# Even attention loop: six transposes in two banks with one copy, and one fed stretch in a step

### What does this kernel compute?

```python
def diff_attend(q, k, v, lam):
    s = jnp.einsum('bqhmd,bkhmd->bhmqk', q, k).astype(jnp.float32) * (A_QK ** -0.5)
    p = jax.nn.softmax(s, axis=-1)
    a = p[:, :, 0] - lam * p[:, :, 1]
    return jnp.einsum('bhqk,bkhd->bqhd', a, v.astype(jnp.float32))

def short_conv(b, c, u, w):
    z = c * u
    y = lax.conv_general_dilated(z, w.reshape(CONV_W, 1, BRANCH_W).astype(z.dtype),
                                 window_strides=(1,), padding='SAME',
                                 dimension_numbers=('NWC', 'WIO', 'NWC'),
                                 feature_group_count=BRANCH_W)
    return b * y
...
    mod_c = (silu_cc @ w_mod[l] + b_mod[l])[None, None, :]
```

### What does the change do?

In a step the order on TensorE becomes: both scores; on even steps from 6 on the values of the pair that began six steps ago; on the odd steps 8j+3 a modulation, on 8j+5 its rows' transposition; all fed pieces in one stretch (3, 5, 3, 5 in four steps where 3, 3, 4, 6 were); and then all transposes of step s-3. For 768 keys these go into banks 4 and 5 together, opened as a pair, so that whatever is next opened in bank 5 waits for the copy out of the pair. ScalarE makes one copy of 768 columns of them, at the head of the next step.

```diff
@@ -448,17 +448,16 @@
                 for t in range(n) for hh in range(2)]
         PAIR_STEPS = 2 * (LT + ST)
         keys_of = lambda s: S + L if EVEN[s][0] else L
-        parts_of = lambda s: (0, 4) if EVEN[s][0] else (0,)
-
-        FEED_E = ((2, 1), (2, 1), (2, 2), (3, 3))
+
+        FEED_E = ((2, 1), (3, 2), (2, 1), (3, 2))
 
         GRANULE_STEPS = 8
-        MOD_AFTER = {GRANULE_STEPS * j + 2: mod for j, mod in EVEN_MODS.items()}
+        MOD_AFTER = {GRANULE_STEPS * j + 3: mod for j, mod in EVEN_MODS.items()}
         TURN_AFTER = {step + 2: mod for step, mod in MOD_AFTER.items() if mod[1] < 4}
 
         def even_units(s):
 
-            in_step, rest = divmod(s - 5, GRANULE_STEPS)
+            in_step, rest = divmod(s - 6, GRANULE_STEPS)
             known = in_step + 1 if in_step in EVEN_MODS or in_step < 0 else in_step + 2
             return min(fed["e"][2 * s - 1] + ROOM, UNITS[SLIM[0]][0] + 4 * known + 3)
 
@@ -1054,19 +1053,18 @@
                         mm = pe.matmul(acc[:, c0:c1], q, k[:, c0:c1], start=True, stop=True)
                     fills_bank(mm, key)
 
-            def turn_even(s, c):
+            def turn_even(s):
                 pe.wait_ge(sig("e_p"), s + 1)
-                key = ("e", "T", s, c)
-                acc = open_bank(key, 4)
-                for kt in range(c, min(keys_of(s) // P, c + 4)):
-                    mm = pe.transpose(acc[:, P * (kt - c):P * (kt - c) + P], map_place(s, 0)[:, P * kt:P * kt + P], ident)
+                key = ("e", "T", s)
+                acc = open_two(key, 4) if EVEN[s][0] else open_bank(key, 4)
+                for kt in range(keys_of(s) // P):
+                    mm = pe.transpose(acc[:, P * kt:P * kt + P], map_place(s, 0)[:, P * kt:P * kt + P], ident)
                 fills_bank(mm, key)
 
             def values_even(d):
                 pr, n = EVEN[2 * d][1], keys_of(2 * d) // P
                 for hh in range(2):
-                    for c in parts_of(2 * d):
-                        consumed(pe, ("e", "T", 2 * d + hh, c))
+                    consumed(pe, ("e", "T", 2 * d + hh))
                 if d == 0:
                     for i in range(ST + LT):
                         consumed(pe, ("e_v", i))
@@ -1082,33 +1080,30 @@
             pieces, n = (piece for chunk in SLIM for piece in slim(chunk)), len(EVEN)
             for s in range(n):
                 score_even(s)
-                if s >= 3:
-                    turn_even(s - 3, 0)
-                if s >= 5 and s % 2:
-                    values_even((s - 5) // 2)
-                feed("e", pieces, FEED_E[s % 4][0])
-                if s >= 3 and EVEN[s - 3][0]:
-                    turn_even(s - 3, 4)
-                feed("e", pieces, FEED_E[s % 4][1])
+                if s >= 6 and s % 2 == 0:
+                    values_even((s - 6) // 2)
                 if s in MOD_AFTER:
                     modulate_whole(*MOD_AFTER[s], 5)
                 if s in TURN_AFTER:
                     turn_row(*TURN_AFTER[s], open_bank(("modT", *TURN_AFTER[s]), 5))
-
+                for n_pieces in FEED_E[s % 4]:
+                    feed("e", pieces, n_pieces)
+                if s >= 3:
+                    turn_even(s - 3)
 
             pool[0] = APART_E
-            turn_even(n - 3, 0)
+            values_even(n // 2 - 3)
             unit("gc", 0, X, C)
-            turn_even(n - 3, 4)
+            turn_even(n - 3)
             unit("gc", 1, X, C)
-            turn_even(n - 2, 0)
             values_even(n // 2 - 2)
             unit("gc", 2, X, C)
-            turn_even(n - 2, 4)
+            turn_even(n - 2)
             unit("gc", 3, X, C)
-            turn_even(n - 1, 0)
+            turn_even(n - 1)
             unit("gc", 4, X, C)
-            turn_even(n - 1, 4)
+            values_even(n // 2 - 1)
+
             def mean_squares(first):
                 for i in range(first, first + 2):
                     pe.wait_ge(sig("sq"), i + 1)
@@ -1117,7 +1112,6 @@
                     fills_bank(pe.matmul(acc[:, :], square("ones_blk"), E_SQ[:, SIX[i], :], start=True, stop=True), key)
 
             unit("gc", 5, X, C)
-            values_even(n // 2 - 1)
             mean_squares(0)
             for i, _ in enumerate(tiles("gc", 6, X, C)):
                 if i == 2:
@@ -1849,7 +1843,7 @@
             def exps_even(s, m):
                 key, w, c = ("e", "S", s, m), keys_of(s), 2 * (s % 4) + m
                 if m == 0 and s >= 4:
-                    filled(act, ("e", "T", s - 4, parts_of(s - 4)[-1]))
+                    filled(act, ("e", "T", s - 4))
                 if m == 1 and s >= 2:
                     act.wait_ge(sig("e_p"), s - 1)
                 act.wait_ge(sig("e_neg"), 2 * s + m + 1)
@@ -1857,13 +1851,13 @@
                 frees(act.activation(map_place(s, m), PS[:, 512 * b:512 * b + w], ACT.Exp,
                                      bias=scr(NEGMAX + c), accum_out=scr(ROWSUM + c)), key)
 
-            def turned_even(s, c):
+            def turned_even(s):
                 d, hh = s // 2, s % 2
                 if d >= 2:
                     filled(act, ("e", "O", d - 2))
-                key, w = ("e", "T", s, c), min(keys_of(s) - P * c, 512)
-                ps = filled(act, key)
-                frees(act.copy(E_PT[:, 2 * (d % 2) + hh, P * c:P * c + w], ps[:, 0:w]), key)
+                key, w = ("e", "T", s), keys_of(s)
+                filled(act, key)
+                frees(act.copy(E_PT[:, 2 * (d % 2) + hh, 0:w], PS[:, 4 * 512:4 * 512 + w]), key)
 
             def values_even(d):
                 x, pr, t, _ = EVEN[2 * d]
@@ -1882,34 +1876,31 @@
 
             n = len(EVEN)
             for s in range(n):
-                if s - 1 in MOD_AFTER:
-                    guest_rows(MOD_AFTER[s - 1])
-                if s - 1 in TURN_AFTER:
-                    turned_row(TURN_AFTER[s - 1])
-                if s >= 3:
-                    turned_even(s - 3, 0)
+                if s >= 4:
+                    turned_even(s - 4)
                 exps_even(s, 0)
+                if s >= 6 and s % 2 == 0:
+                    values_even((s - 6) // 2)
                 exps_even(s, 1)
-                if s >= 3 and EVEN[s - 3][0]:
-                    turned_even(s - 3, 4)
-                if s >= 5 and s % 2:
-                    values_even((s - 5) // 2)
+                if s in MOD_AFTER:
+                    guest_rows(MOD_AFTER[s])
+                if s in TURN_AFTER:
+                    turned_row(TURN_AFTER[s])
                 if s:
                     fed_even(s - 1)
                     high(even_units(s))
             gate_units = UNITS["gc"]
-            turned_even(n - 3, 0)
+            turned_even(n - 4)
+            values_even(n // 2 - 3)
             high(fed["e"][2 * n - 1] + ROOM)
-            turned_even(n - 3, 4)
             high(gate_units[0] + ROOM)
-            turned_even(n - 2, 0)
+            turned_even(n - 3)
+            high(gate_units[1] + ROOM)
             values_even(n // 2 - 2)
-            high(gate_units[1] + ROOM)
-            turned_even(n - 2, 4)
             high(gate_units[2] + ROOM)
-            turned_even(n - 1, 0)
+            turned_even(n - 2)
             high(gate_units[3] + ROOM)
-            turned_even(n - 1, 4)
+            turned_even(n - 1)
             values_even(n // 2 - 1)
             act.wait_ge(sig("conv_in_read"), 8)
             act.dma_start(E_BROW, dram["rows"][4:5, :].broadcast_to((P, D))).then_inc(sig("gate_rows0_in"), 16)
@@ -2644,8 +2635,8 @@
             while conv_from <= n:
                 conv_from = next(conv)
 
-            for s, c in ((n - 2, 4), (n - 1, 0), (n - 1, 4)):
-                filled(dve, ("e", "T", s, c))
+            for s in (n - 2, n - 1):
+                filled(dve, ("e", "T", s))
             values, squares_of, roots_of = six_of(E_Q), six_wide(E_SQ), six_wide(E_RS)
             for i in SIX:
                 pairs, own = ((i,), range(LT, LT + ST)) if i < 4 else ((2 * i - 8, 2 * i - 7), range(LT))
```

### What does the profiler show before the change?

The page is one execution under the profiler, slowest core; times in us unless marked ns, Lnnn a source line. Parts: engine busy times, 40 slices in busy tenths (PEclk is TensorE's granted clock), DMA queues, the critical chain, the costliest instruction groups (busy, mean ns, idle before and its releaser), DMA issues.

```text
span 1252.9 us, 19557 instructions
## 1 busy us (share of the span) xinstructions
PE 1222.0 (98%) x7148; PEld 989.4 (79%) x7148; DVE 673.4 (54%) x1294; ACT 625.2 (50%) x1338; POOL 461.4 (37%) x360
## 2 busy tenths in 40 slices
PE   7999999999999999999999999999999999999997
PEld 5877777777788878988878788787878888777786
DVE  4576974766403344757465756624715700655353
ACT  6544235665532455733366666636336512755543
POOL 5544353222353645521332333232352323222351
PEclk9999999999999999999999999999999999999999
DMA  6331442101432623240435322212263321222443
GB/s 238 110 109 67 175 162 101 35 35 35 152 101 70 233 98 106 100 152 1 146 136 199 136 92 102 102 35 86 83 218 130 123 101 67 86 84 68 169 126 110
DMA packets 28574, 140.33 MB, mean 112 GB/s; under 512 B 4321, under 2 KB 5729, under 8 KB 16001
## 3 DMA queue, kind: packets, MB, share of 16 engines
q1 hardware_dynamic: 21728, 117.72, 26.8%
q10 hardware_dynamic: 6752, 21.35, 5.1%
HBM read 122.74 MB, written 6.29 MB: 103 GB/s over the span
## 4 chain that ended last, share of the span: by engine, by line
PE 77%; DVE 11%; ACT 6%; issue 3%; POOL 2%; DMA 1%; ACTq 0%; DVEq 0%; POOLq 0%; SPq 0%
PE psum L663 47%; PE psum L803 5%; PE psum L693 5%; DVE arena L2370 2%; PE psum L845 2%; DVE small L2367 2%; PE psum L1078 2%; PE psum L942 2%; PE psum L651 2%; POOL w_low L1265 2%; PE psum L1062 1%; PE psum L1054 1%; PE psum L1204 1%; PE psum L1221 1%; PE psum L923 1%
## 5 line engine op out<-in xcount | busy, mean ns | idle before, releaser
L1265 POOL TENSOR_TENSOR w_low<-w_raw,w_high 128x512 fp32r<-128x512 f32 x256 | 348.7, 1374 | 630.2 <-ACT w_high L1453 629.4
L1453 ACT CAST w_high<-w_raw 128x512 fp32r<-128x512 f32 x256 | 153.9, 622 | 255.5 <-PE psum L663 166.9
L663 PE MATMUL psum<-x_high,w_high 128*128 128x512 f32 x528 | 219.7, 416 | 3.5 <-DVE x_low L2207 1.0
L663 PE MATMUL psum<-x_high,w_low 128*128 128x512 f32 x528 | 206.5, 391 | 0.0
L663 PE MATMUL psum<-x_low,w_high 128*128 128x512 f32 x528 | 206.3, 391 | 0.0
L663 PEld LDWEIGHTS psum<-x_high,w_high 128*128 128x128 f32 x528 | 99.7, 189 | 31.7 <-issue 11.6
L663 PEld LDWEIGHTS psum<-x_high,w_low 128*128 128x128 f32 x528 | 99.1, 188 | 21.6
L663 PEld LDWEIGHTS psum<-x_low,w_high 128*128 128x128 f32 x528 | 99.7, 189 | 16.7 <-issue 1.2
L663 PE MATMUL psum<-w_high,x_high 128*128 128x512 f32 x224 | 88.4, 395 | 0.8 <-POOL w_low L1265 0.6
L663 PE MATMUL psum<-w_high,x_low 128*128 128x512 f32 x224 | 87.3, 390 | 0.0
L2585 DVE TENSOR_REDUCE small<-psum 128x1 f32<-128x768 f32 (+1 forms) x96 | 70.0, 771 | 32.1 <-PE psum L1054 31.9
(11 more groups left out here) (486 smaller groups left out, 2789.0 us busy)
## 6 DMA issues: line engine op xcount, KB each, us to landing
w_raw<-stream SPq DMA_DIRECT2D x97, 1024.0 KB, 4.9
x_kept<-arena ACTq DMA_DIRECT2D x8, 512.0 KB, 4.5
arena<-x_kept ACTq DMA_DIRECT2D x8, 512.0 KB, 6.4
arena<-bias ACTq DMA_DIRECT2D x8, 512.0 KB, 4.2
q_masked<-e_q_high SPq DMA_DIRECT2D x24, 96.0 KB, 2.5
arena<-x SPq DMA_DIRECT2D x4, 512.0 KB, 5.3
arena<-x ACTq DMA_DIRECT2D x4, 512.0 KB, 5.4
arena<-ctx ACTq DMA_DIRECT2D x4, 512.0 KB, 4.3
```

Source lines behind the costliest of these rows:

```text
L663: mm = pe.matmul(o, l, r, start=(first and n == 0 and kind != "fc"), stop=(last and n == len(passes) - 1))
L1265: pool.tensor_tensor(PLACE[u][1], RAW[:, g % 2, u % 4, :], PLACE[u][0].bitcast(F32), ALU.subtract).then_inc(w_lo, 1)
L1453: act.copy(PLACE[u][0], RAW[:, g % 2, u % 4, :]).then_inc(w_hi, 1)
```

### What were the times without the change?

| | us |
|---|---|
| median of 3 runs | 1255.57 (1253.93 to 1256.4) |
| the profiled execution | 1254.67 |
| its span | 1252.9 |
| TensorE matmuls busy | 1222.0 (98%) |
| VectorE busy | 673.4 (54%) |
| ScalarE busy | 625.2 (50%) |
| GpSimd busy | 461.4 (37%) |
| first and last matmul of even scores start | 622.7 and 816.6 |
| TensorE's named waits from 622 to 830 | 1.0 (modulation for a DMA), 0.6 (a transpose for ScalarE's copy), 0.5, 0.2 |

### Did it help?

Run time went up by 1.1%.

The kernel got slower: 1269.33 us (median of 4, 1266.93 to 1269.83) against 1254.75 us for the kernel before (median of 4), ratio 1.0109, 95% interval 1.0097 to 1.0122. The profiled execution took 1268.84 us, its span went from 1252.9 to 1266.7 us, 13.8 more.

The account below looks back on a forecast made before the run. TensorE was taken to bound the even loop. Added waits of 9.3 us, plus 1 for ScalarE reaching its copy late, minus 1.5 for vanished waits, gave about +9 us: 1264.5 us, range 1257 to 1270.

Parts of the forecast that it names:

- The bound: Even loop: TensorE is the bound, its named waits there 2.3 us of some 197; the change takes no matmul away.
- What the change saves: ScalarE's transposes copy: one of about 0.80 us, 0.16 less a step, off the path; fewer matmul switches bring next to nothing.
- The strongest way to the faster side: Even loop: wait hidden, some 0.09 us saved at each of 32 dropped switches, about 1252.5 us; faster by over 0.2%: 0.13.
- The wait before values: Values in bank 5 wait for the transposes' copy: 1.9 us in 8 steps, 4.3 in 6, 0.95 behind the loop.
- Modulation and its rows: Both, in bank 5, wait behind the scores for the transposes' copy: 0.7 us in 3 steps, 1.4 in 2.
- ScalarE late: ScalarE reaches its copy late where exponentials and casts of the step before run over: 1 us added.
- The credit: Even loop: 1.5 us given back for waits of the kernel before that vanish.

### Why was the prediction right, and one term too small?

**The cause.** The kernel is slower because six transposes now fill banks 4 and 5 together, and values, modulation and its rows, which are written to bank 5, must wait for ScalarE's one copy of 768 columns. With bank 5 left out of the transposes, and all else of the change kept, the kernel took 1258.9 us beside 1255.9 for the kernel before, where the changed one, by its ratio, stands at 1269.6: 10.7 of 13.7 us. With the pair of banks and its one copy put alone into the kernel before, and the old order of the step, it took 1274.6 us.

**How close it was.** I forecast 9 us more and a range up to 1270 us; measured were 1269.33 us, 14.6 more than the 1254.75 beside it, 0.7 us under the end of the range. The mechanism was the one forecast; one term of the sum was too small by 3.4 us, and about 1.5 us had no term at all.

**The bound.** I said that TensorE bounds the loop and that the change takes no work from it. It holds: 7148 matmuls on both sides, and 12.3 of the 13.8 us by which the span grew are waits of TensorE.

**What the change saves.** I said that one copy for two is off the path, and that fewer switches between kinds of matmul bring nothing. The copy took 801 ns, as estimated from the two smaller ones (0.80), and ScalarE waited before it. With bank 5 untied from the transposes, the kernel with all the saved copies and switches was still no faster than before (ratio 1.0025), so neither saving reaches the end. The strongest way to the faster side, 1252.5 us through a hidden wait and 0.09 us saved at each dropped switch, did not happen. The chain of waits has no such 0.09: four and two transposes took 0.44 + 0.22 us before, six together take 0.66 or 0.67 after.

**The wait before values.** I forecast that the scores cover the copy but for 0.24 us at 8 even steps and 0.71 at 6, with 0.95 behind the loop, 7.1 us. Measured: 15 waits, 7.8 us: 0.33 or 0.34 at six of the eight, 0.80 at five of the six, 1.03 behind the loop. Each of these is some 0.1 us longer, because the way from the last transpose through the copy to the first values matmul is 1.02 us, not 0.95: the last part, from the copy's end back to TensorE, is 0.13 and not 0.05. The kernel before had that price in its trace: where its transposes waited for ScalarE's copy of the values, 0.14 us lie between the copy's end and the transposes (821.87 to 822.01 us). That the values have to wait at all goes with a rule which the Trainium skill states in PSUM — Partial Sum Buffer, section PSUM bank collisions raise a hardware error: two engines may not use one bank and the same 32 partitions at once, and software has to order them. No run here shows a collision.

**Modulation and its rows.** They were forecast to wait behind the scores in the same way, 2.1 us in five places, three short and two long. Measured: 1.9 us in five places, four of 0.28 or 0.29 and one of 0.75. So the waits were longer than forecast and the count of long ones was one too high. Three transpositions of rows run in the loop (L758, eight matmuls each), not four as the description of the kernel before has it.

**ScalarE late.** This is the term that was too small: I added 1 us for copies that ScalarE reaches late, because exponentials and casts ahead of them run over. It was 4.4: twice 1.5 us in which the transposes waited for the copy of the values, and 1.4 us in which scores waited for exponentials. In the first, ScalarE itself is idle for most of the time before. The timeline of the changed kernel at one of the two places, start, length, engine, what (L1259 makes a weight part, L1288 scales the second map, L2588 combines the maps, L2614 and L2618 belong to the convolution, L2576 takes the maxima, L1851 is the exponential, L1866 the copy of the values, L1061 the transposes):

```profile
647.45 2.53 POOL L1259 TENSOR_TENSOR w_low<-w_raw,w_high 128x512 fp32r<-128x512 f32 x2 [4.01 <-ACT w_high L1447]
...
649.97 0.98 POOL L1288 TENSOR_SCALAR arena<-arena,small 128x768 f32<-128x768 f32 x1
...
650.98 1.02 DVE L2588 SCALAR_TENSOR_TENSOR arena<-arena,small 128x768 f32<-128x768 f32 x1 [1.61 <-POOL arena L1288]
...
651.92 0.74 DVE L2614 SCALAR_TENSOR_TENSOR e_conv<-e_conv_in,cols_sb,e_conv 128x511 f32<-128x511 f32 x1
652.70 0.75 DVE L2618 SCALAR_TENSOR_TENSOR e_conv<-e_conv_in,cols_sb,e_conv 128x511 f32<-128x511 f32 x1
...
653.44 1.80 DVE L2576 TENSOR_REDUCE small<-psum 128x1 f32<-128x768 f32 x2
...
654.47 0.90 ACT L1851 ACTIVATE arena<-psum,small 128x768 f32<-128x768 f32 x1 [3.31 <-DVE small L2576]
...
655.36 0.26 ACT L1866 COPY arena<-psum 128x128 f32<-128x128 f32 x1
...
655.76 0.85 PE L1061 MATMUL psum<-squares_sb,arena 128*128 128x128 f32 x6 [1.51 <-ACT arena L1866]
```

GpSimd does two weight parts (2.53 us) before it scales the second map, VectorE combines the maps 1.61 us late, then does two operations of the convolution, and only at 653.44 takes the maxima of scores that were there at about 651. ScalarE stood 3.31 us for them, and its copy of the values stands in its list behind that exponential. When values no longer waited for the transposes' copy but transposes still waited for the values' copy, these two waits stayed (3.6 us, 1259.5 us in all); when neither waited for the other, they moved to the scores (4.0 us, 1258.9 us in all), and the time was the same within the intervals. So the 3.0 of the 13.7 us that stay with bank 5 untied are not its price. The trace puts them on when GpSimd's and VectorE's other work falls and on what ScalarE has ahead of the copy, but that is read from it and not tested: which of the moved parts (uneven feeding of 3 and 5 pieces, the later weights, the values' copy between two exponentials) makes it, no run separated.

**The credit.** I gave 1.5 us back for waits of the kernel before that vanish; of its 2.3 us, all but 0.5 are gone, 1.8.

**The sum.** 7.8 + 1.9 + 4.4 - 1.8 = 12.3 us of waits. A group of 24 values matmuls takes 1.53 us behind a wait and 1.46 without, so 15 of them add about 1.0 by an estimate from these two lengths; the forecast had no such term. That gives 13.3 of the 13.8 us of span; 0.5 stay without a row.

### What carries over to other kernels?

Two copies merged into one save an engine's fixed part, but a bank pair that is opened together is also freed together: count what else is written to either bank, and what the matmul engine has to do between the last write and that next use. Here it had 0.24 or 0.70 us against a round trip of 1.02. Where a merged copy is wanted, the pair should hold nothing that another step of the loop needs soon, or the matmul engine needs enough other work in between; and the list of waits of the bounding engine, not the busy time of the relieved one, says whether it paid.

### What did the runs show of the hardware that was not expected?

A wait can cost more than its length. With the transposes moved ahead of the last fed pieces TensorE stood 2.23 us, went on at a granted clock of 1.00 for 0.9 us, and then got 0.57 and 0.50 for 2.8 us and 0.78 for 2 more before it was back at 1.00; that cost 1.6 us on top, in each of two places. Of its two levels 0.50 is 1.2 GHz and 1.00 is 2.4 GHz. By the Trainium skill, TensorE: Matmul & The Clock Gate, section What's actually happening, the clock gate has these two states and is set by how busy the engine has been. The trace agrees on the levels, with 0.50 and 1.00 in the stretches that lie wholly at one of them. In the changed kernel itself a wait of 1.51 us left the clock at 1.00. With the pair of banks alone in the kernel before, a wait of 1.03 us was followed by 0.61 for 2.5 us and 0.76 for 3 more, which again cost 1.6 us, while fourteen other waits of the same length left it at 1.00. So the length of the single wait does not tell which one is punished; what does, no run here shows.
